# Value projection accumulated in four K steps spread over a head's products, with one shared bank for scores, transposes and value products

**Trace summary.** The page is one execution under the profiler, slowest core; times in us unless marked ns, Lnnn a source line. Parts: engine busy times, 40 slices in busy tenths (PEclk is TensorE's granted clock), DMA queues, the critical chain, the costliest instruction groups (busy, mean ns, idle before and its releaser), DMA issues.

```text
span 973.6 us, 14446 instructions; the slowest of 8 cores (963.6 to 973.6 us)
## 1 busy us (share of the span) xinstructions
PE 857.8 (88%) x5330; PEld 783.7 (80%) x5330; DVE 586.2 (60%) x1141; ACT 509.4 (52%) x1198; POOL 232.7 (24%) x151
## 2 busy tenths in 40 slices
PE   2878989997997997979979979798899979999985
PEld 1677978897997997979979979797888866888764
DVE  3977644655546646656366376566864545466965
ACT  4746455654555564554555645555843436435664
POOL 1624021222422425324224253254000100000000
PEclk9989999999898998998989989999989989999989
DMA  8032630040041221310322213121642542124552
GB/s 276 30 90 85 169 134 22 34 140 24 33 142 54 77 87 33 122 42 34 120 76 77 73 48 123 40 79 42 202 155 87 161 172 66 65 87 138 191 210 89
DMA packets 22125, 95.60 MB, mean 98 GB/s; under 512 B 2532, under 2 KB 2548, under 8 KB 21672
## 3 DMA queue, kind: packets, MB, share of 16 engines
q1 hardware_dynamic: 20304, 87.04, 26.8%
q0 software_dynamic: 1664, 7.36, 2.3%
q10 hardware_dynamic: 88, 0.28, 0.2%
HBM read 94.15 MB, written 0.52 MB: 97 GB/s over the span
## 4 chain that ended last, share of the span: by engine, by line
PE 57%; DVE 23%; ACT 9%; issue 7%; DMA 3%; POOL 0%; ACTq 0%; DVEq 0%; POOLq 0%
PE bank L411 17%; PE bank L412 16%; PE bank L413 16%; DVE w_lo L1336 7%; ACT w_hi L1009 4%; DVE q_lo L1736 3%; ACT p L1021 2%; DMA b_wg<-in_wg 1%; PE bank L843 1%; DVE small L1417 1%; PE bank L836 1%; DVE small L1419 1%; DVE p L1439 1%; DVE qk L1352 1%; DMA gains<-in_gains 1%
## 5 line engine op out<-in xcount | busy, mean ns | idle before, releaser
L1336 DVE TENSOR_TENSOR w_lo<-w_raw,w_hi 128x512 fp32r<-128x512 f32 (+1 forms) x396 | 309.4, 813 | 221.4 <-ACT w_hi L1009 221.0
L706 POOL TENSOR_TENSOR w_raw<-w_raw 128x512 f32<-128x512 f32 x120 | 172.7, 1450 | 418.2 <-DVE w_lo L1336 300.6
L1009 ACT ACTIVATE w_hi<-w_raw 128x512 fp32r<-128x512 f32 (+1 forms) x396 | 237.4, 640 | 50.4 <-POOL w_raw L706 24.0
L411 PE MATMUL bank<-t_hi,w_hi 128*128 128x256 f32 x480 | 145.3, 303 | 55.7 <-DVE qk L1352 40.2
L411 PE MATMUL bank<-w_hi,h_hi 128*128 128x384 f32 (+1 forms) x392 | 145.9, 372 | 9.1 <-DVE w_lo L1336 6.0
L411 PEld LDWEIGHTS bank<-t_hi,w_hi 128*128 128x128 f32 x480 | 95.6, 199 | 61.7 <-DVE qk L1352 43.0
L412 PE MATMUL bank<-w_lo,h_hi 128*128 128x384 f32 (+1 forms) x392 | 140.8, 359 | 0.0
L413 PE MATMUL bank<-w_hi,h_lo 128*128 128x384 f32 (+1 forms) x392 | 140.4, 358 | 0.0
L413 PE MATMUL bank<-t_hi,w_lo 128*128 128x256 f32 x480 | 139.8, 291 | 0.0
L412 PE MATMUL bank<-t_lo,w_hi 128*128 128x256 f32 x480 | 139.7, 291 | 0.0
L411 PE MATMUL bank<-h_hi,w_hi 128*128 128x256 f32 (+1 forms) x400 | 126.1, 315 | 15.0 <-DVE h_lo L1401 8.9
(11 more groups left out here) (299 smaller groups left out, 1338.7 us busy)
## 6 DMA issues: line engine op xcount, KB each, us to landing
w_raw<-in_weights SPq DMA_DIRECT2D x83, 512.0 KB, 4.7
w_raw<-in_weights SPq DMA_DIRECT2D x52, 768.0 KB, 5.1
y<-in_xT SPq DMA_DIRECT2D x4, 512.0 KB, 7.5
y<-in_mT POOLq DMA_DIRECT2D x2, 1024.0 KB, 8.6
x<-in_xN POOLq DMA_DIRECT2D x4, 512.0 KB, 8.6
bias<-in_bias POOLq DMA_DIRECT2D x1, 1024.0 KB, 13.7
b_later<-in_later POOLq DMA_DIRECT2D x1, 576.0 KB, 5.3
b_masks<-in_masks POOLq DMA_DIRECT2D x1, 512.0 KB, 6.3
```

Of the source, the lines that this page charges most:

```text
L411: pe.matmul(out, a[0], b[0], start=first, stop=False, skip_group_check=True)
L706: pool.tensor_tensor(out, a, b, op).then_inc(sum_done, 1)
L1009: act.activation(w_hi[:, PART_PLACE[k]:PART_PLACE[k] + PART_SIZE[k]], raw_part(k), ACT.Copy).then_inc(hi_done, 1)
L1336: dve.tensor_tensor(w_lo[:, c], raw_part(k), w_hi[:, c].bitcast(F32), ALU.subtract).then_inc(lo_done, 1)
```

**Starting point.**

| | before |
|---|---|
| time, median of 3 runs | 973.16 us (971.76 to 973.78) |
| profiled execution | 975.45 us, span of its slowest core 973.6 us |
| TensorE busy | 857.8 us (88%) |
| VectorE busy | 586.2 us (60%) |
| ScalarE busy | 509.4 us (52%) |
| GpSimd busy | 232.7 us (24%) |
| chain that ended last | PE 57%, DVE 23%, ACT 9%, issue 7%, DMA 3% |
| granted TensorE clock, slowest core | 0.951 |

**Reference program.**

```python
def dilated_mixer(qkv):
    for g, (w, d) in enumerate(DIL_GROUPS):          # 3 groups
        base = 3 * g * DIL_WIDTH
        q, k, v = [qkv[..., base + c * DIL_WIDTH: base + (c + 1) * DIL_WIDTH].reshape(Bn, S, DIL_HEADS, HEAD_DIM) for c in range(3)]
        o, lse = dilated_window_group(q, k, v, w, d)
        outs.append(o)
        lses.append(lse)
    wts = jax.nn.softmax(jnp.stack(lses, 0), axis=0)
    o = jnp.sum(wts[..., None] * jnp.stack(outs, 0).astype(F32), axis=0)
    return o.reshape(Bn, S, DIL_WIDTH)

def layer_a(x, mem, ln_g, w_in, mem_ln_g, w_mem, w_out):
    h = rms_norm(x, ln_g)
    z = h @ w_in
    ...
    y_mix = dilated_mixer(qkv).astype(x.dtype)
    y_mem = memory_attention(q_mem, rms_norm(mem, mem_ln_g), w_mem)
    y = jnp.concatenate([y_mix, y_mem], axis=-1) * jax.nn.silu(gate)
    return x + y @ w_out
```

**Change tried.** A value step now covers two of the eight rows of K for all four token tiles at once, in banks 2 to 5, and the four steps of a head stand before products 2, 7, 12 and 17 (in head 0 before 11, 13, 15 and 17). ScalarE evicts the four banks behind products 17 to 20 (`keep_values`). `S`, `T` and `PV` all use bank 6. Attention steps are placed by product number, memory attention one step per product, and the joining moves to products 7, 8 and 9 (6, 7 and 8 for head 7). Values are loaded in four pieces per head instead of two.

```diff
+VALUE_TURNS, FIRST_VALUE_TURNS = (2, 7, 12, 17), (11, 13, 15, 17)
 def join_turns(e):
-    return (5, 6, 7) if e < DIL_HEADS - 1 else (9, 10, 11)
+    return (7, 8, 9) if e < DIL_HEADS - 1 else (6, 7, 8)
 def attention_turns(e):
-    scores, turned, product = ((1, 2, 3, 4), (11, 12, 13, 14), 16) if e < DIL_HEADS - 1 else ((5, 6, 7, 8), (14, 15, 16), None)
+    scores, turned, product = ((1, 3, 5, 6), (13, 14, 15, 16), 18) if e < DIL_HEADS - 1 else ((1, 2, 3, 4), (10, 11, 12), None)
 def turn_of(step):
-    if step[0] == "v" and step[1] > 0:
-        return step[1] - 1, step[2]
     if step[0] == "qk" and step[1] > 0:
-        return step[1] - 1, NT + 7 * step[2] + step[3]
+        return step[1] - 1, 7 * step[2] + step[3]
     if step[0] == "gate" and step[1] >= LATE:
-        return DIL_HEADS - 1, NT + 7 * (step[1] - LATE) + step[2]
+        return DIL_HEADS - 1, 7 * (step[1] - LATE) + step[2]
+def kept_values(step):
+
+    late = 7 * step[2] + step[3] - VALUE_TURNS[-1] if step[0] == "qk" else -1
+    return (step[1], late) if late >= 0 else None
@@ program_steps
-            values = [("v", h, r) for r in range(NT)]
+            values = dict(zip(VALUE_TURNS if h else FIRST_VALUE_TURNS, [("v", h, s) for s in range(NT)]))
-        for i, piece in enumerate(values + products, NT - len(values)):
+        for i, product in enumerate(products):
             if h == 0:
-                u = i if i < NT else NT + (i - NT) // 3
-                if i < NT or (i - NT) % 3 == 0:
-                    steps += [("MPV", (u - 4) // 2)] if u >= 4 and u % 2 == 0 else []
-                    steps += [("MT", u - 2)] if 2 <= u <= 9 else []
-                    steps += [("MS", u - 1)] if 1 <= u <= 8 else []
+                steps += [("MPV", (i - 4) // 2)] if 4 <= i <= 10 and i % 2 == 0 else []
+                steps += [("MT", i - 2)] if 2 <= i <= 9 else []
+                steps += [("MS", i)] if i <= 7 else []
             else:
                 steps += [(kind, h - 1, *rest) for kind, *rest in attention_turns(h - 1).get(i, [])]
-            steps += [piece]
+            steps += [values[i]] if i in values else []
+            steps += [product]
@@ slot_source
-        return "a_win", range(KC // 2 * key[2], KC // 2 * (key[2] + 1)), [((3 * g + 2) * DIL_W + key[1] * HD, HD) for g in range(NG)]
+        return "a_win", range(2 * key[2], 2 * key[2] + 2), [((3 * g + 2) * DIL_W + key[1] * HD, HD) for g in range(NG)]
@@ banks_of
     if kind in ("S", "T"):
-        return [(2 if kind == "S" else 4) + step[2] % 2]
+        return [6]
+    if kind == "v":
+        return [2, 3, 4, 5]
@@ gpsimd
-                    pool.wait_ge(neg_done, NT * h)
+                    moved(pool, ("S", h - 1, NT - 1))
@@ tensor
                 elif kind == "v":
-                    tok = step[2] * P
-                    for key in slots_of(step):
-                        for k, w in zip(slot_source(key)[1], weights(key)):
-                            mm = three(pe, z[:, 0:VW], [a[:, k, tok:tok + P] for a in h], w, k == 0, k == KC - 1)
+                    of = split_part(parts_of(step)[0])
+                    for i in range(2):
+                        k = 2 * step[2] + i
+                        for r, b in enumerate(banks_of(first_of(step))):
+                            mm = three(pe, bank[b][:, 0:VW], [a[:, k, r * P:(r + 1) * P] for a in h], [a[:, i, :] for a in of],
+                                       k == 0, k == KC - 1)
@@ scalar
+                elif step[0] == "qk" and step[1] > 0 and step[2:] == (0, A11):
+
+                    act.wait_ge(q12_done, 2 * step[1])
+            def keep_values(hd, r):
+
+                after(act, ("v", hd, NT - 1))
+                b, home = banks_of(("v", hd, 0))[r], v[hd % 2]
+                act.activation(home[:, r, HD:], bank[b][:, HD:VW], ACT.Copy)
+                for w in range(NT):
+                    x = act.activation(home[QW * r:QW * (r + 1), w, 0:HD], bank[b][QW * w:QW * (w + 1), 0:HD], ACT.Copy)
+                x.then_inc(free[b], 1)
-                elif kind == "v":
-                    after(act, step)
-                    r, of, home = step[2], bank[bs[0]], v[step[1] % 2]
-                    act.activation(home[:, r, HD:], of[:, HD:VW], ACT.Copy)
-                    for w in range(NT):
-                        x = act.activation(home[QW * r:QW * (r + 1), w, 0:HD], of[QW * w:QW * (w + 1), 0:HD], ACT.Copy)
-                    x.then_inc(free[bs[0]], 1)
+                if kept_values(step) is not None:
+                    keep_values(*kept_values(step))
```

More of the change, by code:

```diff
@@ L142, in program_steps @@
             products = [p for g in range(NG) for p in unit("qk", h, g)]
-            values = [("v", h, r) for r in range(NT)]
+            values = dict(zip(VALUE_TURNS if h else FIRST_VALUE_TURNS, [("v", h, s) for s in range(NT)]))
         else:
-            products, values = unit("gate", 2) + unit("gate", 3), []
-        for i, piece in enumerate(values + products, NT - len(values)):
+            products, values = unit("gate", 2) + unit("gate", 3), {}
+        for i, product in enumerate(products):
             if h == 0:
-                u = i if i < NT else NT + (i - NT) // 3
-                if i < NT or (i - NT) % 3 == 0:
-                    steps += [("MPV", (u - 4) // 2)] if u >= 4 and u % 2 == 0 else []
-                    steps += [("MT", u - 2)] if 2 <= u <= 9 else []
-                    steps += [("MS", u - 1)] if 1 <= u <= 8 else []
+                steps += [("MPV", (i - 4) // 2)] if 4 <= i <= 10 and i % 2 == 0 else []
+                steps += [("MT", i - 2)] if 2 <= i <= 9 else []
+                steps += [("MS", i)] if i <= 7 else []
             else:
                 steps += [(kind, h - 1, *rest) for kind, *rest in attention_turns(h - 1).get(i, [])]
-            steps += [piece]
+            steps += [values[i]] if i in values else []
+            steps += [product]
     steps += [("T", DIL_HEADS - 1, NT - 1), ("PV", DIL_HEADS - 1)]
@@ L181, in slots_of @@
     if kind == "v":
-        return [("v", step[1], i) for i in range(2)]
+        return [step]
     if kind == "gates":
@@ L191, in parts_of @@
         return [step]
+    if step[0] == "v":
+        return [(step, 0)]
     return [(key, i) for key in slots_of(step) for i in range(slot_rows(key) // part_rows(key))]
@@ L335, in first_banks @@
             pos += step[-1] == 6
-        elif step[0] in ("gate_col", "km", "v"):
+        elif step[0] in ("gate_col", "km"):
             out[step] = turn[pos % 3]
@@ L352, in banks_of @@
         return [Z_BANK[step]]
-    if kind in CHUNKED and step[-1] > 0:
+    if kind in (*CHUNKED, "v") and step[-1] > 0:
         return []
@@ L845, in _ @@
                     hd = step[1]
-                    moved(pe, ("T", hd, NT - 2))
+                    moved(pe, ("v", hd, 0))
                     moved(pe, ("T", hd, NT - 1))
@@ L1117, in _ @@
                 highs(MAKE_NOW[n])
-                if turn_of(step) is not None and turn_of(step)[1] == (0 if kind == "v" else NT):
-                    if kind == "v" or step[1:] == (LATE, A11):
-                        move_queries(turn_of(step)[0], 2)
+                if turn_of(step) is not None and turn_of(step)[1] == 0:
+                    move_queries(turn_of(step)[0], 2)
                 if kind == "gates":
```

**After the run.** New time over old: 1.0314, so slower.

The changed kernel is slower: 1003.38 us median (999.1 to 1009.06, 4 runs) against 972.46 us (971.42 to 973.78) for the kernel before on the same chip; ratio 1.0314, 95% interval 1.0289 to 1.034. The forecast was 944 us.

A forecast was written before the change was run, and what follows sets the result against it. TensorE was taken to set the pace through the eight head blocks, stopping once per head. 973 - 56 (stops) + 16 (first scores) + 8 (head 0) + 8 (shared bank) = 949 us, taken as 944 us; 80% range 923 to 962.

The forecast's parts named there:

- The join stop goes: Joining of softmax parts, once per head block: TensorE's stop of up to 5.6 us vanishes, the second value step covering it.
- The 4.0 us query split runs during the third value step: Head blocks: VectorE's 4.0 us query split was to run while TensorE does the third of four value steps.
- nearly all 56 us of the stops would go: Seven joins inside head blocks, about 8 us lost at each with the slow clock: nearly all 56 us saved.
- 2.5 us of slow clock per head: Behind each join stop: matmul starts 0.21 instead of 0.12 us apart for some 5 us, estimated loss 2.5 us.
- First scores wait 2 us: First scores behind the last value step: four ScalarE value evictions back to back cost 2 us per head, 16 in all.
- Shared bank, 1 us per head: One bank for scores and transposes: about 1 us per head, 8 us in all, including the final gate units.
- Head 0, 8 us: Head 0: memory-attention steps one product apart on single banks instead of one value step apart cost 8 us.
- The other side: Shared-bank uses wait about 1 us each, raw-weight ring delays sums: 64 us replace 56, about 1005 us; slower: 0.09.

**Why the prediction was wrong.**

**The main cause.** The changed kernel took 1003.4 us against 972.5 us before, because VectorE came late, beside GpSimd's work, and the score steps were crowded. The change took away the one long stop of a head block, 5.56 us, and put three in its place, 9.05 us together: 4.48 us at a product behind the query split (VectorE's four subtractions that form the low halves of the queries), 2.60 us at the fourth score step and 1.97 us at the first. Over seven blocks on one core that is 457.3 us before and 482.4 us after, 25.0 us of the measured loss. The largest of the three comes from where GpSimd's halving of the bias fell: with all work kept and the halving put ahead of the third unit's weight sums, the changed kernel took 977.6 us instead of 1004.9 us, as much as the kernel before (ratio 1.0002, interval 0.995 to 1.0054). The other two come from the placing of the score steps, the first close behind the copies of the queries and the fourth one product behind the third on the same bank: with the scores before products 2, 3, 5 and 7 instead of 1, 3, 5 and 6, their waits over seven blocks fell from 14.2 and 17.1 us to 3.9 and 2.9 us, and a block from 68.4 to 64.0 us. With the scores spread and the halving left out, a block took 59.9 us and the kernel 949.2 us.

**The join stop goes: right.** The forecast said that the 5.6 us stop at the joining of the softmax parts would vanish because a value step covers it. In the changed kernel no stop of TensorE lies at the join. The reason given was incomplete. The stop was laid to many small operations; by the traces they were also slow, beside GpSimd's weight sums (363.45 to 369.62 us in the block before). The four 32x8 operations and the 128x8 one took 1.77 and 1.21 us there, and 0.72 and 0.17 us after, where they ran with GpSimd idle. No run tests this part alone. Before, then after:

```profile
363.20 1.77 DVE L1417 TENSOR_TENSOR small<-small 32x8 f32<-32x8 f32 x4
365.00 1.21 DVE L1419 TENSOR_TENSOR small<-small 128x8 f32<-128x8 f32 x1
...
312.72 0.72 DVE L1433 TENSOR_TENSOR small<-small 32x8 f32<-32x8 f32 x4
313.47 0.17 DVE L1435 TENSOR_TENSOR small<-small 128x8 f32<-128x8 f32 x1
```

**"The 4.0 us query split runs during the third value step": the step that failed.** It took a duration from the kernel before as if it belonged to the operation, and took the start for granted. The split is four operations of 0.28 us when nothing holds them; before, one of them took 3.4 us under the bias halving, and TensorE waited only 0.18 us, as the value product and more products were at hand (with the halving left out, the kernel before stayed at a ratio of 1.0021, interval 0.9968 to 1.0074). After the change, joining and scaling stand directly ahead of the split, GpSimd's weight sums fall on the scaling (3.21 instead of 1.14 us) and on the first two operations of the split, and its halving on the third: 6.32 us in all, 3.7 us of them in that one. The value step was over before the split had begun. So the step that nearly all 56 us of the stops would go failed: the stop moved, and cost 4.48 us and the slow clock again. The 56 us hold 2.5 us of slow clock per head; by the forecast's own spacings, 0.21 instead of 0.12 us for 5 us, they are 2.1 us, a difference too small to matter.

**First scores wait 2 us: right in size.** The forecast laid 2 us per head to the value evictions of ScalarE ahead of the first scores; it was 14.2 us over seven blocks. Part of it is more than these evictions themselves: the first of them began at 348.17 us, though the last value step had ended at 344.80 us, because ScalarE stood in its queue behind its own part of a weight split, which waited 5.38 us for GpSimd's sum:

```profile
347.63 0.63 ACT L1019 ACTIVATE w_hi<-w_raw 128x512 fp32r<-128x512 f32 x1 [5.38 <-POOL w_raw L714]
348.17 0.36 ACT L1106 ACTIVATE v<-bank 128x256 f32<-128x256 f32 x1
348.43 1.09 ACT L1108 ACTIVATE v<-bank 32x128 f32<-32x128 f32 x4
```

**Shared bank, 1 us per head: mis-sized.** The forecast gave the one bank for scores and transposes 8 us in all. It was 17.1 us over seven blocks, nearly 2.5 us each, at the fourth score, and 3.0 us more at transposes; the fourth score is the one that stands one product behind the third. VectorE reached the third score late, behind two weight splits (VectorE's low halves of weight parts) of 1.4 us that take 0.69 us when GpSimd is idle (its sums ran from 299.76 to 305.84 us):

```profile
301.63 1.41 DVE L1352 TENSOR_TENSOR w_lo<-w_raw,w_hi 128x512 fp32r<-128x512 f32 x1 [1.41 <-ACT w_hi L1019]
302.97 0.41 DVE L1368 TENSOR_TENSOR qk<-qk,bank 128x256 f32<-128x256 f32 x1
303.30 1.42 DVE L1352 TENSOR_TENSOR w_lo<-w_raw,w_hi 128x512 fp32r<-128x512 f32 x1
...
304.70 0.41 DVE L1586 CUSTOM_DVE_ANT_0 p<-bank,bias 128x256 f32<-128x256 f32 x1
```

The bank alone is not the cause: with one bank for scores and transposes, the kernel before kept its block at 65.2 us. How much of the 17.1 us two banks would save at this spacing was not measured.

**Head 0, 8 us: too high.** The forecast gave 8 us to the memory-attention steps of head 0, which come one product apart. Its block took 78.2 us instead of 74.6 us, 3.6 us more. The gate units at the end took 3.4 us more.

**The other side.** The prediction named about 1005 us as the slow outcome, close to the measured time, but by waits of 1 us at every use of the bank and a raw-weight ring that delays the sums. The waits found are two of 2.0 to 2.6 us and one of 4.5 us per head, and with one bank alone the kernel before lost almost nothing; that sum was close by chance.

**What to carry to other kernels.**

A duration read from a trace belongs to what ran beside it: compare the least, the median and the most of one instruction (here 0.28 to 3.7 us) before moving it or covering it. When an order is changed, ask of each engine off the critical path where its long instructions will now fall; moving one 5.4 us instruction of each head gave back 27 us. And leave more than one product between two steps that share a PSUM bank, as the reader of the first may stand in a queue.

**What the runs showed of the hardware.**

VectorE operations with both inputs in SBUF, and scalings from SBUF to SBUF, took longer beside GpSimd's work on SBUF: a 128x128 subtraction took 0.28 us alone and up to 3.7 us, a 128x256 scaling 0.34 and up to 1.39 us. Evictions that read PSUM and one SBUF tile stayed at 0.41 to 0.42 us all the time. The Trainium skill, SBUF — State Buffer, "Who interferes with whom", says that whichever of the two engines starts first has their shared port pair for its whole instruction, and that a VectorE operation with two SBUF inputs contends with a GpSimd instruction that reads SBUF. The trace of the changed kernel agrees for the weight sums: the first two subtractions of the split ended at 327.66 and 328.95 us, each about 0.15 us behind the end of a sum, 327.51 and 328.81 us. For the halving it agrees in part: the third subtraction took 3.72 us and ended at 332.59 us, and the fourth took 0.28 us, though the halving is recorded until 334.18 us (recorded spans of GpSimd are rough).

Of TensorE's clock, on core 1 of the changed kernel: it was granted 0.50, the 1.2 GHz level, for 3 to 5.5 us behind each of the stops of 3.9 to 4.5 us, while behind the stops of 2.0 to 2.2 us at the first scores matmuls went on at full pace; behind the stops of 2.1 to 2.7 us at the fourth score it was slow in five of seven blocks. In the seven blocks of this core, 18.6 us of the 25.0 us are waits (64.8 against 46.2 us, by the lines of the two wait views); the other 6.4 us are mostly this clock, granted 0.93 on average against 0.95 before. The rest of the kernel, where the change does nothing, was 7.3 us shorter on core 1, at a granted clock of 0.98 instead of 0.95; the difference was largest in the first 25 us of the output projection, 1.00 instead of 0.89. Why the grant differs there was not tested.
